# Weights, gelu, a matmul and a table load moved within a two-layer hybrid backbone

## The edit

The dt weights of both layers get a buffer of their own, loaded once at the start, and leave the rotation of slots. Gelu, cut into a square, a tanh and VectorE's steps, moves from among the first convolutions to the convolutions numbered 7 to 11 in the wide group and behind the last one in the narrow group; the decays no longer wait for it, and it waits for the last user of the buffers it shares with them. In retention the variance matmul of the round before is issued ahead of the wait for the masked scores. The load of the rope tables and the start states, and two of GpSimd's clears, move from the retention stage into the norm stage ahead of it.

```diff
         lruh = AR.alloc("lruh", [128, L, 12], F32)
+        wdt = AR.alloc("wdt", [128, L, 8, 6], BF16)
         NSLOT = 3
...
                 order += [(la, 0, ("ada", i)) for i in ADA[l, g]["s"]]
-                order += [(l, g, (n,)) for n in ("lru", "z", "dt")]
+                order += [(l, g, (n,)) for n in ("lru", "z")]
                 order += [(l, g, ("xbc", 0)), (l, g, ("xbc", 1))]
...
 
-        USER = dict(ada="pe_ada", q="pe_rp", k="pe_rp", v="pe_rp", g="pe_rp", z="pe_sz", dt="pe_sdt", xbc="pe_sx",
+        USER = dict(ada="pe_ada", q="pe_rp", k="pe_rp", v="pe_rp", g="pe_rp", z="pe_sz", xbc="pe_sx",
                     lru="pe_lg", out="pe_out", upv="pe_up", upg="pe_up", dn="pe_dn")
...
 
-        def sp_ret(q, e, l, g, R, seg0, nseg):
+        def sp_ret_in(q, e, l, g, R, seg0, nseg):
             ntok = nseg * SEGT
...
                     e.dma_start(out=R.rope[i][:], in_=rope_d[i, seg0 * SEGT:seg0 * SEGT + ntok, :].rearrange("(c p) f -> p c f", p=128)).then_inc(*tick("ld_rope", l, i, by=16))
+
+        def sp_ret(q, e, l, g, R, seg0, nseg):
             for n in range(nseg):
...
                 stage_end(q, e, "sp", l, g, "start")
+                sp_ret_in(q, e, l, g, B.ret, seg0, nseg)
                 stage_end(q, e, "sp", l, g, "norm1")
...
                     pe_ada(q, e, 1 if (l, g) == (0, 1) else l, late[w // 3])
+                if s2 == 0 and y > 0:
+                    variance(y - 1)
                 q.wait_ge(*at("dve_rA", *K, w))
...
                     ins.then_inc(*tick("pe_rin", l, w))
-                if s2 == 0 and y > 0:
-                    variance(y - 1)
             variance(3 * ntb - 1)
...
             M.note("pe_lg", "piece", wl)
-            wv, wi = pe_piece(q, l, g, ("dt",))
+            q.wait_ge(*at("ld_pool", "wdt", 1))
             q.wait_ge(*at("act_gl", *K, 2 * ntb - 2))
...
                 for kc in range(8):
-                    ins = e.matmul(out=ps[6][:, c * 6:c * 6 + 6], lhsT=chunk(hT, kc, c), rhs=wv[:, kc, :], start=(kc == 0), stop=(kc == 7))
+                    ins = e.matmul(out=ps[6][:, c * 6:c * 6 + 6], lhsT=chunk(hT, kc, c), rhs=wdt[:, l, kc, :], start=(kc == 0), stop=(kc == 7))
             ins.then_inc(*tick("pe_sdt", *K))
-            M.note("pe_sdt", "piece", wi)
 
...
 
-            for j in range(ntb):
+            for x in range(3):
+                tap0(x)
+
+            def gelu_square(j):
                 for i in (2 * j, 2 * j + 1):
-                    q.wait_ge(*at("act_gl", *K, i))
-                    if i >= 2:
-                        q.wait_ge(*at("dve_gelu", *K, i - 2, 2))
+                    q.wait_ge(*(at("dve_gelu", *K, i - 2, 2) if i >= 2 else at("dve_lb", *K, 3)))
                     e.activation(out=U.gs[i % 2][:], in_=U.glT[:, i // ntb, i % ntb * 512:(i % ntb + 1) * 512], func=AF.Square).then_inc(*tick("act_gelu", *K, i, 0))
-                tap0(j)
+
+            def gelu_tanh(j):
                 for i in (2 * j, 2 * j + 1):
...
                     e.activation(out=U.gs[i % 2][:], in_=U.gs[i % 2][:], func=AF.Tanh, scale=0.7978845608028654).then_inc(*tick("act_gelu", *K, i, 1))
-            for x in range(ntb, 3):
-                tap0(x)
 
...
                     q.wait_ge(*at("act_gate", *K, (u * 2 + 1) * ntb - 1))
-                    q.wait_ge(*(at("dve_lb", *K, u - 2) if u >= 2 else at("dve_gelu", *K, 2 * ntb - 1, 2)))
+                    if u >= 2:
+                        q.wait_ge(*at("dve_lb", *K, u - 2))
                     e.activation(out=U.ga[u][:], in_=U.ga[u][:], func=AF.Exp, scale=cu, bias=cu).then_inc(*tick("act_la", *K, u))
...
                     decays(1)
+                if x in (7, 9)[:ntb]:
+                    gelu_square((x - 7) // 2)
+                if x in (8, 10)[:ntb]:
+                    gelu_tanh((x - 8) // 2)
             for i in range(7 * ntb - 1, 5 * ntb):
...
 
-            for j in range(ntb):
-                for i in (2 * j, 2 * j + 1):
+            q.wait_ge(*at("pe_sdt", *K))
+            e.tensor_tensor(out=Z.dt[:], in0=bc(ps[6][:, 0:nch * 6].rearrange("p (a b) -> p a b", b=6).unsqueeze(1), [128, 2, nch, 6]), in1=bass.AP(pk, l * NPK + PK_DTB, [[L * NPK, 128], [6, 2], [0, nch], [1, 6]]), op=ALU.add).then_inc(*tick("dve_dt", *K))
+
+            def gelu(j):
+
+                for i in (2 * j - 2, 2 * j - 1) if j > 0 else ():
+                    gl, gs = U.glT[:, i // ntb, i % ntb * 512:(i % ntb + 1) * 512], U.gs[i % 2][:]
+                    q.wait_ge(*at("act_gelu", *K, i, 1))
+                    e.scalar_tensor_tensor(out=gl, in0=gs, scalar=1.0, in1=gl, op0=ALU.add, op1=ALU.mult).then_inc(*tick("dve_gelu", *K, i, 2))
+                for i in (2 * j, 2 * j + 1) if j < ntb else ():
                     gl, gs = U.glT[:, i // ntb, i % ntb * 512:(i % ntb + 1) * 512], U.gs[i % 2][:]
...
                     e.tensor_tensor(out=gs, in0=gs, in1=gl, op=ALU.mult).then_inc(*tick("dve_gelu", *K, i, 1))
-                if j == 0:
-                    q.wait_ge(*at("pe_sdt", *K))
-                    e.tensor_tensor(out=Z.dt[:], in0=bc(ps[6][:, 0:nch * 6].rearrange("p (a b) -> p a b", b=6).unsqueeze(1), [128, 2, nch, 6]), in1=bass.AP(pk, l * NPK + PK_DTB, [[L * NPK, 128], [6, 2], [0, nch], [1, 6]]), op=ALU.add).then_inc(*tick("dve_dt", *K))
-                conv(j)
-                for i in (2 * j, 2 * j + 1):
-                    gl, gs = U.glT[:, i // ntb, i % ntb * 512:(i % ntb + 1) * 512], U.gs[i % 2][:]
-                    q.wait_ge(*at("act_gelu", *K, i, 1))
-                    e.scalar_tensor_tensor(out=gl, in0=gs, scalar=1.0, in1=gl, op0=ALU.add, op1=ALU.mult).then_inc(*tick("dve_gelu", *K, i, 2))
 
...
                     q.wait_ge(*at("dve_lb", *K, 2 + ch))
+                    q.wait_ge(*at("dve_gelu", *K, 2 * ntb - 1, 2))
                     e.tensor_tensor(out=U.gb[ch][:], in0=U.gi[ch][:], in1=U.gi[2 + ch][:], op=ALU.add).then_inc(*tick("dve_hsum", *K, ch))
...
 
-            for x in range(ntb, 7 * ntb):
+            for x in range(7 * ntb):
                 conv(x)
...
                     recur(3)
-                if x == 5 * ntb:
+                if ntb == 2 and x in (7, 9, 11):
+                    gelu((x - 7) // 2)
+                if ntb == 2 and x == 11:
                     recurred()
+            if ntb == 1:
+                gelu(0)
+                gelu(1)
+                recurred()
             q.wait_ge(*at("act_sm", *K))
...
             K = (l, g)
-            e.memset(ap=R.KTp[:], constant=0.0)
             e.memset(ap=R.Vp[:], constant=0.0)
-            if g == 0:
-                e.memset(ap=R.Sbf[:], constant=0.0)
             e.drain().then_inc(*tick("pool_zero", *K))
...
             e.dma_start(out=onesb[:], in_=cmat_d[4]).then_inc(*tick("ld_pool", "onesb", by=16))
+            for l in range(L):
+                off, nk, ncols = POFF[("dt",)]
+                e.dma_start(out=wdt[:, l].rearrange("p a b -> p (a b)"), in_=wpk_d[l][:, off:off + nk * ncols]).then_inc(*tick("ld_pool", "wdt", l, by=16))
             load_free(q, e, -1)
...
                 stage_end(q, e, "pool", l, g, "start")
+                e.memset(ap=B.ret.KTp[:], constant=0.0)
+                if g == 0:
+                    e.memset(ap=B.ret.Sbf[:], constant=0.0)
                 stage_end(q, e, "pool", l, g, "norm1")
```

## What the kernel has to compute

```python
def mixer(h, states, p, pos):
    proj = h @ p['w_in']
    q, k, v, g, z, xbc, dt_raw, xl, gl = jnp.split(proj, offs, axis=-1)
    q, k = rope_2d(q, *pos), rope_2d(k, *pos)          # latent tokens only
    o, rf, rb = bidir_scan(q, k, v, v, la_f, la_b, ...)
    mu = jnp.mean(o, axis=-1, keepdims=True)
    var = jnp.mean(jnp.square(o - mu), axis=-1, keepdims=True)
    y_ret = (o - mu) * lax.rsqrt(var + EPS) * norm_g * jax.nn.silu(g)
    xbc = jax.nn.silu(dwconv(xbc, p['ssd_conv_w'], p['ssd_conv_b']))
    dt = jax.nn.softplus(dt_raw + p['ssd_dt_bias'])    # two directions
    y_ssd = ...                                        # scan over xbc, dt
    xl = dwconv(xl, p['lru_conv_w'], p['lru_conv_b'])
    hf, hb = lru_dir(xl, 0, h0f), lru_dir(xl, 1, h0b)  # gates, decays, scan
    y_lru = (hf + hb) * jax.nn.gelu(gl)
    return jnp.concatenate([y_ret, y_ssd, y_lru], axis=-1) @ p['w_out']
```

## Baseline

| what | value |
|---|---|
| median of 3 runs | 2147.79 us (2146.2 to 2152.48) |
| profiled execution | 2153.16 us, span of the slowest core 2151.6 us |
| spans of the 8 cores | 2130.3 to 2151.6 us, granted clock 0.845 to 0.851 |
| PE busy | 68% of the span |
| VectorE busy | 57% |
| ScalarE busy | 42% |
| GpSimd busy | 18% |
| chain that ended last | PE 35%, VectorE 24%, issue 17%, ScalarE 8%, GpSimd 5%, DMA 5%, GpSimd's queue 4% |

### Profiler output for the unedited kernel

The page is one execution under the profiler, slowest core; times in us unless marked ns, Lnnn a source line. Parts: engine busy times, 40 slices in busy tenths (PEclk is TensorE's granted clock), DMA queues, the critical chain, the costliest instruction groups (busy, mean ns, idle before and its releaser), DMA issues.

```text
span 2151.6 us, 30397 instructions; the slowest of 8 cores (2130.3 to 2151.6 us)
## 1 busy us (share of the span) xinstructions
PE 1467.5 (68%) x10338; PEld 955.1 (44%) x10338; DVE 1232.3 (57%) x1902; ACT 902.1 (42%) x1518; POOL 386.3 (18%) x412
## 2 busy tenths in 40 slices
PE   0177644669999765459937673466899976646993
PEld 0044432327884344238514343343788433423850
DVE  1276367847992225649527545874899313564943
ACT  1433464445550235445243356434655115634513
POOL 2043004610000120410003400461000002050000
PEclk9997776889999887679968786778899998867996
DMA  9456301073324383058724511106332442106753
GB/s 202 79 88 113 54 16 42 1 114 73 60 55 81 57 141 54 15 87 144 125 45 88 92 22 29 42 1 110 77 60 38 85 79 47 21 15 108 136 95 117
DMA packets 49094, 156.57 MB, mean 73 GB/s; under 512 B 14000, under 2 KB 22064, under 8 KB 39728
## 3 DMA queue, kind: packets, MB, share of 16 engines
q0 software_dynamic: 27360, 130.67, 35.2%
q1 hardware_dynamic: 21584, 23.96, 3.6%
HBM read 271.88 MB, written 13.39 MB: 133 GB/s over the span
## 4 chain that ended last, share of the span: by engine, by line
PE 35%; DVE 24%; issue 17%; ACT 8%; POOL 5%; DMA 5%; POOLq 4%; DVEq 1%; ACTq 0%; SPq 0%; PEldq 0%
PE psd L794 11%; DVE uacc L1470 8%; PE psd L761 4%; DVE actT L1460 4%; POOLq L383 4%; DMA wbuf<-wpk 4%; PE psd L680 4%; PE psd L498 3%; POOL X L1533 2%; DVE cacc L1282 2%; POOL Vss L1527 2%; PE psd L526 2%; DVE tmpx L1120 2%; PE psd L589 1%; PE psd L779 1%
## 5 line engine op out<-in xcount | busy, mean ns | idle before, releaser
L779 PE MATMUL psd<-h2T,wbuf 128*128 128x258 bf16 x4224 | 481.5, 275 | 46.6 <-DVE h2T L1251 46.6
L779 PEld LDWEIGHTS psd<-h2T,wbuf 128*128 128x128 bf16 x4224 | 410.4, 98 | 117.8 <-issue 55.3
L373 POOL DMA_DIRECT2D wbuf<-wpk x172 | 91.7, 538 | 1336.5 <-PE psd L779 513.4
L794 PE MATMUL psd<-actT,wbuf 128*128 128x512 bf16 x1056 | 237.6, 389 | 20.0 <-DVE uacc L1472 20.0
L1413 DVE SCALAR_TENSOR_TENSOR xT<-psd,modT,xT 128x512 f32<-128x512 f32 x96 | 72.1, 751 | 286.7 <-PE psd L794 199.7
L1472 DVE SCALAR_TENSOR_TENSOR uacc<-psd,pk,uacc 128x512 f32<-128x512 f32 x264 | 198.2, 751 | 27.8 <-DVE uacc L1470 0.5
L1105 ACT ACTIVATE uacc<-psd,pk 128x512 f32<-128x512 f32 x264 | 194.9, 766 | 42.0 <-PE psd L779 41.2
L1470 DVE SCALAR_TENSOR_TENSOR uacc<-psd,pk,uacc 128x512 f32<-128x512 f32 x264 | 196.5, 744 | 25.8 <-ACT uacc L1105 25.8
L794 PEld LDWEIGHTS psd<-actT,wbuf 128*128 128x128 bf16 x1056 | 105.4, 100 | 151.3 <-issue 32.7
L1093 ACT ACTIVATE uacc<-uacc 128x512 f32<-128x512 f32 x132 | 83.2, 630 | 193.2 <-DVE uacc L1472 193.2
L498 PE MATMUL psd<-wbuf,hT 128*128 128x384 bf16 x576 | 112.7, 349 | 41.2 <-DVEq L383 39.0
(11 more groups left out here) (201 smaller groups left out, 2169.3 us busy)
## 6 DMA issues: line engine op xcount, KB each, us to landing
wbuf<-wpk POOLq DMA_DIRECT2D x72, 1024.0 KB, 13.1
wbuf<-wpk POOLq DMA_DIRECT2D x32, 704.0 KB, 7.8
wbuf<-wpk POOLq DMA_DIRECT2D x24, 768.0 KB, 7.9
wbuf<-wpk POOLq DMA_DIRECT2D x32, 256.0 KB, 5.2
yT<-yo SPq DMA_DIRECT2D x24, 256.0 KB, 2.1
o_ssd<-Sst SPq DMA_DIRECT2D x24, 192.0 KB, 1.9
xT<-xT SPq DMA_DIRECT2D x8, 512.0 KB, 30.7
wbuf<-wpk POOLq DMA_DIRECT2D x8, 512.0 KB, 6.6
```

The lines of the kernel that those rows point to most:

```text
L779: ins = e.matmul(out=pair(pd[u % 4])[:, s2, 0:258], lhsT=wv[:, kc, j * 128:(j + 1) * 128], rhs=B.h2T[:, kc, 2 * p + s2, :], start=(kc == 0 ...
L794: ins = e.matmul(out=ps[i % 7][:, :], lhsT=wv[:, kc, :], rhs=B.actT[:, kc, tb * 512:(tb + 1) * 512], start=(kc == 0), stop=(kc == 21))
```

## Forecast, written ahead of the run

The prediction took the chain of waits, stage by stage, as the bound, since every engine waits for all others at stage boundaries. Its terms, -12 -11 -7 +3 +7 = -20 us, gave 2128 us, range 2112 to 2144.

## On the chip

The kernel now needs 0.81% less time.

The changed kernel took 2130.76 us (median) beside 2147.79 us for the kernel before: ratio 0.9919, 95% interval [0.9901, 0.9937]. The forecast of 2128 us, range 2112 to 2144, held the time. Three of its nine runs took 2173 to 2232 us, at a lower granted clock on the cores of one die; the times here are medians over all runs of a kernel, and the ratios, by which kernels are compared, leave such runs out. The profiled execution of the changed kernel took 2128.32 us, with a span of 2126.8 us on its slowest core and 2123.0 us on core 0, the core that the rows of before come from.

A forecast was written before the change was run, and what follows sets the result against it.

The forecast's parts named there:

- The first of the two weight pieces for xbc: Wide groups, after the gates: loading in dt's place removes waits of 10.2 and 7.7 us; -11 of 18 us net.
- a longer drain: GpSimd's drain at the end of layer one's retention: its last DMA becomes the 1 MB xbc piece, adding 5 to 7 us.
- The rope loads: Wide token group, both layers: table loads asked for only after the norm become hidden in the norm; -12 us.
- The variance matmul: Retention: issued earlier, it shortens some five rounds by 1 to 1.5 us each where loads do not bind; -7 us.
- Gelu behind the decays of the wide groups: Wide groups: decays freed of about 6 us each, against added VectorE steps and ScalarE table loads; +3 us in sum.
- The 7 us on a full VectorE: Convolutions' last half, wide groups: gelu's steps for four blocks add about 7 us where VectorE is already full.
- The extra table loads of ScalarE: Convolutions' last half, wide groups: moving gelu there adds ScalarE table loads of 1.28 us.
- The narrow groups, with gelu behind the last convolution: Narrow groups: gelu after the last convolution costs +3.5 us each, plus one more output piece in a drain; +5 to +8.

## Afterwards

### Why the prediction was right, and where its terms were not

The main cause of the 17 us is the slot that dt's weights leave. With dt's own buffer as the only change the kernel took 0.991 of the time before [0.989, 0.9929], the same as the whole change (0.9919 and, run again, 0.9921). The forecast gave that slot only 11 of its 20 us. The rest adds nothing measurable on top of dt's buffer, and about 6 us where dt's weights stay among the pieces and all else is changed (0.9974 [0.9963, 0.9985]): the rope loads and the variance matmul save about 13 us in their stages, and the move of gelu loses about 11 us by the ratios (2137.21 us, ratio 0.9921, against 2124.11 us, ratio 0.9868, with gelu put back). Of these 11 us the profiles find 2 to 4 us, and where the rest lies is open.

The time came out near the forecast partly by luck. The terms, with stage lengths as medians over the cores of one profile before and one after:

- The first of the two weight pieces for xbc, which now loads in dt's place, less the cost of a longer drain, forecast at -11 us: right. Without the waits for it the gates' stages were 8.0 and 6.6 us shorter in the wide groups of the two layers, and GpSimd's longer drain at the end of retention cost 5.8 us in layer one: -8.8 us. That the drain at the end of a stage lasts until GpSimd's last load has landed was read from its end beside the load's landing. It was shown by asking for the pieces from xbc on only after the drain: layer one's last retention stage fell from 45.6 to 39.2 us in the wide group and from 29.2 to 17.8 us in the narrow one, and the kernel to 0.9825 of the time before [0.9806, 0.9844].
- The end of layer one: missing from the forecast, which followed dt's slot at one place and not through the whole rotation. One piece fewer moves every later piece to another slot, and layer two's k piece, which had been issued at 1087.73 us with a drain of 8.30 us behind it, is issued at 1078.24 us: -7.7 us in the layer's last stage, with dt's buffer alone as with the whole change.
- The rope loads, forecast at -12 us: half. The stages of q, k and v lost 2.5 us in layer one and 3.0 us in layer two; in all six profiles with these loads in the norm they took 43.9 to 46.1 and 42.1 to 42.9 us, in the two without 47.0 to 48.5 and 45.0 to 45.2 us. The step that failed is that the whole wait with its issues was counted as gain ("In the norm they are hidden: -12"). TensorE had not stood for all of it: in the kernel before it ran 6.84 us of q projection from 107.04 us on, while the tables loaded, and only then stood 1.70 us for VectorE's first rotated block (its timeline, core 0):

```profile
107.04 6.84 PE L498 MATMUL psd<-wbuf,hT 128*128 128x384 bf16 x24 [9.22 <-DVEq L383]
115.58 0.33 PE L487 MATMUL psd<-identb,qtmp 128*128 128x128 bf16 x3 [1.70 <-DVE qtmp L1177]
```

  In layer one the next wait on the chain, for the v piece, kept its length and began earlier: 14.80 us from 125.78 us before, 15.06 us from 122.97 us after. The 6.5 us counted too much here and the missing 7.7 us above cancel nearly, which is luck.
- The variance matmul, issued earlier, forecast at -7 us where loads do not bind: right in size. The scores of layer two lost 6.5 us in the wide group and 1.1 us in the narrow one; in layer one the wide group ends with its loads, and with dt's weights put back and all else changed that stage was only 1.3 us shorter than before. Part of the 6.5 us goes with the clock: the stage took 38.0 to 38.9 us before, at a mean granted clock of 0.75 to 0.79, and 31.4 to 32.5 us after, at 0.85 to 0.93. With gelu put back six cores ran it at 0.79 and took 32.7 to 32.9 us, so about 5 us stand at like clock. No run put the variance matmul back alone; that it is the cause is read from ScalarE's waits, which fell from about 4 us to under 1 us.
- Gelu behind the decays of the wide groups, forecast at +3 us in sum: +2.0 up to the scan, with a wrong part in it. The 7 us on a full VectorE were right (7.0 us of steps, 8.5 us longer in all). The extra table loads of ScalarE did not come: the tables were loaded 8 times at each of the three places of these stages in both kernels. The Trainium skill's page "ScalarE activation tables: per-element evaluation and per-set limits", section "What a function is on this engine", says that two functions of one set need no switch and that another set is one load of 1283 ns away. The trace agrees: the loads take 1283 ns, and none stands between silu and gelu's tanh.
- The narrow groups, with gelu behind the last convolution, forecast at +5 to +8 us: +8.9. The stages from the first xbc matmul to the scan grew by 3.3 and 3.8 us, and the drain of layer one's narrow group by 1.8 us. The 3.8 us mixes two groups of cores: 45.9 to 46.0 us at a mean granted clock of 0.74 and 48.3 to 49.1 us at 0.69, beside 43.2 to 43.3 us at 0.77 and 45.0 to 45.1 us at 0.70 before.

By these terms, -8.8 - 7.7 - 5.5 - 7.6 + 2.0 + 8.9 = -18.7 us, beside -17.0 us by the medians. The match is closer than the account: the scans of the two wide groups, which no term holds, were 1.7 and 3.4 us shorter in these profiles, at a higher granted clock on most cores, which makes it -23.8 us. The mean span of the eight cores fell by 22.0 us there (2141.6 to 2119.6), while the time is that of the slowest core.

ScalarE's tables in the changed kernel (the groups by line, core 0), and then ScalarE's timeline at the place where gelu's tanh (L961) stands between two silus (L1001):

```profile
L970 ACT ACT_TABLE_LOAD x8 | 10.3, 1283 | 0.1
L983 ACT ACT_TABLE_LOAD x8 | 10.3, 1283 | 0.1
L1001 ACT ACT_TABLE_LOAD x8 | 10.3, 1283 | 0.1
```

```profile
308.68 0.61 ACT L1001 ACTIVATE xsb<-cacc 128x512 bf16<-128x512 f32 x1
...
313.49 0.63 ACT L961 ACTIVATE gs<-gs 128x512 f32<-128x512 f32 x1 [3.04 <-DVE gs L1307]
...
314.63 0.63 ACT L961 ACTIVATE gs<-gs 128x512 f32<-128x512 f32 x1 [0.50 <-DVE gs L1307]
315.16 0.61 ACT L1001 ACTIVATE BCT<-cacc 128x512 bf16<-128x512 f32 x1
```

### What to carry to other kernels

Where buffers rotate in a fixed order, taking a small user out shifts every later load: follow each piece to the place where it is issued, above all the last one ahead of a barrier. A drain of the engine that issues loads lasted here until they had landed, so a load that is not needed in the stage behind the barrier is better issued after it (20 us here by the ratios). Before work is moved off a wait, add up what it costs its own engine at both places: gelu's 7.0 us of VectorE steps held the recurrences back by 7.0 us ahead of the decays, and lengthened the way from them to the scan by 8.5 us behind them.

### What was not expected

The 12 KB dt piece held a slot of the rotation like the 1024 KB pieces around it. What that cost was the place of others in the order: with it gone the first xbc piece was issued at 214.03 us instead of 259.06 us in layer one, and layer two's k piece (768 KB) 9.5 us earlier.

In the wide group of layer one the recurrences behind the decays ended 7.0 us earlier after the first xbc matmul than with gelu put back (44.2 against 51.2 us, core 0), and still the scan began 1.5 us later after it (79.74 against 78.24 us).

Unchanged code moved too: one core's SSD scan of layer two's wide group took 85.6 us and another's 91.6 us in one execution of the changed kernel, at a mean granted clock of 0.80 and 0.72.
